# A hybrid decoder layer on 8 cores: three-chunk front, f32r attention scores, and several smaller moves

### Which function is being tuned?

```python
h = rmsnorm(x, norm1_g)                         # x: 1024 prompt tokens, D=1024; 8 requests x 4 new tokens
a_uv, pool_in, qkv, f_raw, z, xbc, dt_raw, gate_raw = split(h @ w_in)
y_a = u * chunk_spatial_mix(va)                 # A: gating inside 128-token chunks
y_b = multiscale_pool(pool_in)                  # B: trailing means over 2/4/8/16 tokens
s   = q @ k.T * HD**-0.5 + cumsum(logf)[q] - cumsum(logf)[k]
y_c = softmax(where(causal, s, -inf)) @ v       # C: forgetting attention, 4 heads of 64
y_d = rmsnorm(ssd_chunked(silu(conv4(xbc)), dt) * silu(z))    # D: Mamba-2 SSD
x   = x + sum_b(sigmoid(gate_b) * (y_b @ w_branch_b)) @ w_out
g, u = conv3(rmsnorm(x) @ w_up)                 # D_FF = 2816
x   = x + (silu(g) * u) @ w_down
return rmsnorm(x), k, v, logf, and the states of every mixer
```

### Which lines change?

- The front has 3 chunks of 344 columns. The blocks k0, k1, xbc0, xbc1 are all done on a chunk before the next one. x arrives in parts (4, 2, 2), each with its own semaphore, from a layout that is contiguous by chunk; the second k block in two halves. VectorE instead of GpSimd adds up the squares of the first chunk. Warm-up products: 28 instead of 14.
- `h_own` is made from the last x chunk instead of from a load of its own.
- The 4 new tokens' v comes from a small f32 product (`vnew`) instead of a ninth full token block.
- Queries and keys are split into f32r hi and lo, and the decay rows are put into the 64 unused partitions of the keys, so that a score is three f32r products with no further addition; VectorE adds the causal mask in PSUM.
- The probabilities are scaled before they are transposed, and the products with V give y transposed, two heads at a time.
- The steps between the gate blocks are reordered; the residual x and the SSD state move at gate steps instead of at the first branch block.
- Seven small outputs are gathered by GpSimd into one tile and stored with one DMA.
- c blocks 137 instead of 150 columns, down blocks 132 instead of 134. The last merge is on VectorE.

```diff
-NCH = 4
+NCH = 3
-WARM_UP = 14
-Y_DVE = 5
+X_PARTS = [4] + [2] * (NCH - 1)
+FIRST = [("k", 0), ("k", 1), ("xbc", 0), ("xbc", 1)]
+WARM_UP = 28
+Y_DVE = 6
...
-_gate_steps += [... [("ssdsy",), ("sc", 0)], [("ssc",)], [("tp", 0), ("dsum",)]]
-for _h in range(1, NH):
-    _gate_steps += [[("pv", _h - 1), ("sc", _h)] + ..., [("stp",)] if _h == 3 else [], [("tp", _h)]]
-_gate_steps += [[("pv", NH - 1), ("spv",)], [], [("yt",)]]
+                ... [("ssdsy",)], [("sc", 0)],
+                [("nm", 0), ("ssc",)], [("tp", 0), ("dsum",)], [("sc", 1)], [("nm", 1), ("sprob",)], [], [("tp", 1)],
+                [("sc", 2)], [("pv", 0), ("nm", 2)], [("tp", 2)], [("sc", 3)], [("stp",), ("nm", 3)], [("tp", 3)],
+                [("pv", 1)], [("spv",)], [("yt",)]]
+_gate_steps[2] = _gate_steps[2] + [("qp",), ("kb", 0), ("kp", 0)]
...
+RESIDUAL_AT = GATE0 + 14
+STATE_AT = GATE0 + 18
...
-            if kind == ("br", 0):
+            if g == RESIDUAL_AT:
+                sp.wait_ge(sem("ssd_y"), 2)
+                sp.wait_ge(sem("ssd_st"), NSLOT)
+                aux_filled(sp, ("hs",))
+                sp.dma_start(x1[:, :, :], a["x_own"][:, :, BEFORE:]).then_inc(sem("ld_res"), 16)
+            if g == STATE_AT:
                 sp.wait_ge(sem("st_prompt"), NH)
                 sp.wait_ge(sem("st_sample"), NH - 1)
                 aux_drained(sp, ("hs",))
                 store(o["ssd"], st_out[:, :, :, :])
-                aux_drained(sp, ("yt",))
-                sp.wait_ge(sem("yD_done"), 2)
-                sp.wait_ge(sem("stored"), 16 * n_stored[0])
-                sp.dma_start(x1[:, :, :], a["x_own"][:, :, BEFORE:]).then_inc(sem("ld_res"), 16)
...
-        def keys():
+        def first_blocks():
             for c in range(NCH):
-                for b in range(2):
-                    if c == 0:
-                        weights_split(pe, GI["k", b])
-                    chunk_of(GI["k", b], c)
-                    if b == 0 and c in (1, 2):
-                        sum_of_squares(c - 1)
+                for kind in FIRST:
+                    if c == 0 and kind == ("k", 1):
+                        pe.wait_ge(sem("k1_lower"), 1)
+                    elif c == 0:
+                        weights_split(pe, GI[kind])
+                    chunk_of(GI[kind], c)
+                    if kind == (("xbc", 1), ("xbc", 0), ("k", 1))[c]:
+                        sum_of_squares(c)
...
+        def new_values(g):
+            ...
+            for k in range(KD):
+                r = slice(k % NQUAD * QUAD, k % NQUAD * QUAD + QUAD)
+                last = part(aux(job)[r, 0:VW], h_own[:, k, BEFORE:BEFORE + QUAD], raw_of(g)[:, k, :], k < NQUAD, k >= NQUAD)
...
         def scores(h):
-                part(aux(job)[:, :], q_o[r, b, O_OWN:O], kT[r, b, keys], True, False)
-                last = part(aux(job)[:, :], sel[:, SEL_ADD + h * P:SEL_ADD + (h + 1) * P], kb[:, keys], False, half == 0)
-                if half == 1:
-                    last = part(aux(job)[:, 512 - P:512], ident, const("attneg"), False)
+                part(aux(job)[:, :], q_hi[:, h, :], k_hi[:, keys], True, False)
+                part(aux(job)[:, :], q_hi[:, h, :], k_lo[:, keys], False, False)
+                part(aux(job)[:, :], q_lo[:, h, :], k_hi[:, keys], False, True).then_inc(sem("aux_full"), 1)
...
-        def probs_v(h):
+        def probs_v(b):
             for j in range(NSLOT):
-                last = part(ps_y[:, h * HD:(h + 1) * HD], prT[:, j * P:(j + 1) * P], V[:, j, h * HD:(h + 1) * HD],
-                            j == 0, j == NSLOT - 1)
+                for i in range(2):
+                    h = 2 * b + i
+                    last = part(ps_y[i * HD:(i + 1) * HD, b * P:(b + 1) * P], V[:, j, h * HD:(h + 1) * HD],
+                                prT[:, i, j * P:(j + 1) * P], j == 0, j == NSLOT - 1)
...
+        def query_lower():        # VectorE; ScalarE's query_upper copies q_z to q_hi
+            sig(v.tensor_tensor(q_lo[:, :, :], q_z[:, :, :], q_hi[:, :, :].bitcast(F32), ALU.subtract), "q_parts")
+        def key_lower(h):         # VectorE; ScalarE's key_upper(h) copies kT to k_hi
+            sig(v.tensor_tensor(k_lo[r, :], kT[r, h // 2, 0:SEQ], k_hi[r, :].bitcast(F32), ALU.subtract), "k_parts")
+        def key_rows(h):
+            sig(v.tensor_copy(k_hi[r, :], kb[0:64, 0:SEQ]), "k_rows")
+            sig(v.tensor_copy(k_lo[r.start:r.start + 2 * NH, :], kb[LO_ROWS:BROWS, 0:SEQ]), "k_rows")
+        def scale_probs(h):
+            sig(v.tensor_scalar(pr[h % 2][:, :], pr[h % 2][:, :], stat[:, h, 5:6], None, ALU.mult), "pr_scaled")
```

More of the change, by code:

```diff
@@ L99 @@
 FAR = NSLOT - 2
+_SMO = [("ssd_conv", 6 * 2 * CV), ("pool", 2 * 2 * PH), ("k_new", 2 * NQ), ("chunk_v", 2 * NQ), ("logf", NH), ("logf_new", NH)]
+SMO, SMON = {}, 0
+for _n, _w in _SMO:
+    SMO[_n] = slice(SMON, SMON + _w)
+    SMON += _w
 CST, CSTN = {}, 0
@@ L163 @@
 STEPS_AT.setdefault(GI["up", 0, 0], []).append(("sum2",))
+RESIDUAL_AT = GATE0 + 14
+STATE_AT = GATE0 + 18
 def aux_jobs():
-    jobs = [("sum", c) for c in range(NCH + 1)] + [("rcol",)]
+    jobs = [("sum", c) for c in range(NCH)] + [("rcol",), ("vnew",)]
     for g in range(NG):
@@ L187, in proj_jobs @@
 def proj_jobs():
-    jobs = [("k", b, c) for c in range(NCH) for b in range(2)]
+    jobs = [g + (c,) for c in range(NCH) for g in FIRST]
     for g in GROUPS:
-        if g[0] == "k":
+        if g in FIRST:
             pass
@@ L195, in proj_jobs @@
         elif g[0] == "v":
-            jobs += [("v", j) for j in range(NSLOT + 1)]
+            jobs += [("v", j) for j in range(NSLOT)]
         elif g[0] == "br":
@@ L329, in decoder_layer @@
     r2c.close()
+    r2d = ExitStack()
+    for n in range(2):
+        sb(r2d, f"ext_kept_too{n}", [P, XW + CV])
+    sb(r2d, "xT_kept", [P, 2, XW])
+    k_odd = [sb(r2d, f"k_odd{n}", [P, SEQ], F32R) for n in range(2)]
+    sb(r2d, "b_rest", [P, 2 * (XW - SEQ)])
+    k_even = [sb(r2d, f"k_even{n}", [P, SEQ], F32R) for n in range(2)]
+    q_hi = sb(r2d, "q_hi", [P, NH, P], F32R)
+    r2d.close()
     r2e = ExitStack()
@@ L480, in _ @@
         load_w(0)
[L481 to L486, removed]
+        sp.dma_start(pv[:, 0:KD], a["pv"][:, 0:KD]).then_inc(sem("ld_g1"), 16)
+        for part in range(X_PARTS[0]):
+            load_x(0, part)
+        sp.dma_start(raw_of(1)[:, 0:HALF, :], a["wstream"][1][:, 0:HALF, :]).then_inc(sem("ld_k1"), 16)
+        sp.dma_start(raw_of(1)[:, HALF:, :], a["wstream"][1][:, HALF:, :]).then_inc(sem(f"ld_w{RAW[1]}"), 16)
         load_w(2)
-        load_x(2)
-        load_x(3)
         load_w(3)
-        load_x(NCH)
+        load_x(1, 0)
+        load_x(1, 1)
+        load_x(2, 0)
+        load_x(2, 1)
+        sp.dma_start(pv[:, KD:], a["pv"][:, KD:]).then_inc(sem("ld_pv"), 16)
         sp.dma_start(cst[:, :], a["cst"]).then_inc(sem("ld_cst"), 16)
@@ L623, in values @@
             w, w_rest = part_of(w_hi, g), part_of(w_lo, g)
-            for n in range(NSLOT + 1):
-                tok = slice(0, P) if n == 0 else slot(n - 1)
+            for n in range(NSLOT):
+                tok = slot(n)
                 job = ("v", n)
@@ L797, in ssd_sample @@
                 part(ps_y[r, at:at + NQ], xdt[0:NQ, j - FAR, h, :], mTs[:, h, :], False, False)
+            for h in range(NH):
+                r, at = slice(64 * (h % 2), 64 * (h % 2) + 64), (h // 2) * O
                 last = part(ps_y[r, at:at + NQ], h0T[:, h // 2, r], CTe[:, h, :], False)
@@ L806, in scores @@
         def scores(h):
[L807 to L810, removed]
+            pe.wait_ge(sem("q_parts"), 1)
+            pe.wait_ge(sem("k_parts"), h + 1)
+            pe.wait_ge(sem("k_rows"), 2 * (h % 2 + 1))
+            k_hi, k_lo = key_parts(h)
             for half in range(2):
@@ L949, in _ @@
                 weights_loaded(pe, g)
-            elif kind[0] != "k":
+            elif kind not in FIRST:
                 weights_split(pe, g)
-            if kind == ("k", 0):
-                keys()
+            if kind == FIRST[0]:
+                first_blocks()
+            elif kind in FIRST:
+                pass
             elif kind[0] == "xbc":
@@ L1010, in split_hi @@
             g = GI[kind]
+            if kind == ("k", 1):
+                for n, loaded, done in ((0, (sem("ld_k1"), 16), "k1_upper"), (HALF, (sem(f"ld_w{RAW[g]}"), 16), "hi_ready")):
+                    act_e.wait_ge(*loaded)
+                    k = slice(n, n + HALF)
+                    sig(sc.activation(part_of(w_hi, g)[:, k], raw_of(g)[:, k], ACT.Copy), done)
+                return
             weights_loaded(act_e, g)
@@ L1027, in square @@
             x = x_chunk(c)[0]
-            act_e.wait_ge(sem(f"ld_x{c}"), 16)
+            for part in range(X_PARTS[c]):
+                act_e.wait_ge(sem(f"ld_x{c}_{part}"), 16)
             if c >= 1:
@@ L1031, in square, with square_first @@
             sig(sc.activation(sq[:, :, 0:x.shape[2]], x, ACT.Square), "sq_done")
+        def square_first(n):
+            x = x_chunk(0)[0]
```

(111 more changed lines are left out.)

437 lines of the change are left out of this document (247 added, 190 removed).

### What does the profiler show before the change?

How to read it: one execution, slowest core, us unless ns; L and a number is a source line. 1 busy time by engine, 2 the same in 40 slices (tenths; PEclk the granted TensorE clock), 3 DMA queues, 4 the chain that set the end, 5 groups by cost and what they waited for, 6 DMA issues and landing times.

```text
span 427.1 us, 8027 instructions; the slowest of 8 cores (417.8 to 427.1 us)
## 1 busy us (share of the span) xinstructions
PE 403.6 (94%) x3257; PEld 383.4 (90%) x3257; DVE 180.7 (42%) x425; ACT 148.7 (35%) x322; POOL 75.7 (18%) x129
## 2 busy tenths in 40 slices
PE   5889899899999899999999999799999999999994
PEld 4789899799999899986788889699999999999993
DVE  1787474784014662314532211322466665640002
ACT  3956232143268522421332224203533333331110
POOL 1342678211003360000000000622000000000011
PEclk9799999999999999995999999989999999999999
DMA  7859310232008663792443439597888888888861
GB/s 174 236 156 323 133 51 26 74 120 80 0 26 294 188 215 141 158 175 76 145 134 120 135 114 289 162 338 273 270 302 292 264 299 293 288 273 284 290 209 51
DMA packets 29035, 79.78 MB, mean 187 GB/s; under 512 B 4836, under 2 KB 11112, under 8 KB 28872
## 3 DMA queue, kind: packets, MB, share of 16 engines
q1 hardware_dynamic: 28568, 78.55, 57.2%
q0 software_dynamic: 288, 0.53, 0.7%
q10 hardware_dynamic: 144, 0.21, 0.1%
HBM read 78.05 MB, written 1.23 MB: 186 GB/s over the span
## 4 chain that ended last, share of the span: by engine, by line
PE 79%; DMA 9%; ACT 5%; DVE 4%; issue 2%; SPq 1%; POOLq 0%; POOL 0%; ACTq 0%
PE ps_pj L573 35%; PE ps_pj L979 9%; PE ps_pj L555 6%; PE ps_aux L561 6%; PE ps_pj L556 6%; DMA x_in<-in_xT 6%; PE ps_pj L557 6%; PE ps_pj L916 3%; PE ps_y L561 3%; DMA w_raw<-in_wstream 2%; DVE h_lo L1317 1%; DMA out_ssd<-st_out 1%; PE ps_pj L907 1%; PE ps_aux L739 1%; PE ps_st L561 1%
## 5 line engine op out<-in xcount | busy, mean ns | idle before, releaser
L573 PE MATMUL ps_pj<-h_own,w_raw 128*128 128x134 f32 (+1 forms) x672 | 85.0, 283 | 2.3 <-ACT zs L1081 1.5
L573 PEld LDWEIGHTS ps_pj<-h_own,w_raw 128*128 128x128 f32 x672 | 81.5, 193 | 4.4 <-issue 4.3
L573 PE MATMUL ps_pj<-h,w_raw 128*128 128x134 f32 x704 | 81.0, 277 | 0.0
L573 PEld LDWEIGHTS ps_pj<-h,w_raw 128*128 128x128 f32 x704 | 80.9, 189 | 0.0
L555 PE MATMUL ps_pj<-h_hi,w_hi 128*128 128x258 f32 (+1 forms) x208 | 61.9, 298 | 9.8 <-DVE h_lo L1317 6.8
L556 PE MATMUL ps_pj<-h_lo,w_hi 128*128 128x258 f32 (+1 forms) x208 | 59.6, 287 | 0.0
L557 PE MATMUL ps_pj<-h_hi,w_lo 128*128 128x258 f32 (+1 forms) x208 | 59.6, 287 | 0.0
L555 PEld LDWEIGHTS ps_pj<-h_hi,w_hi 128*128 128x128 f32 x208 | 40.2, 194 | 12.3 <-issue 7.3
L979 PE MATMUL ps_pj<-acts,w_raw 128*128 128x134 f32 x352 | 40.7, 277 | 0.0
L979 PEld LDWEIGHTS ps_pj<-acts,w_raw 128*128 128x128 f32 x352 | 40.5, 189 | 0.0
L556 PEld LDWEIGHTS ps_pj<-h_lo,w_hi 128*128 128x128 f32 x208 | 40.3, 194 | 0.1
(11 more groups left out here) (274 smaller groups left out, 546.8 us busy)
## 6 DMA issues: line engine op xcount, KB each, us to landing
w_raw<-in_wstream SPq DMA_DIRECT2D x132, 512.0 KB, 4.9
x_in<-in_xT SPq DMA_DIRECT2D x3, 1032.0 KB, 10.3
w_raw<-in_w_v SPq DMA_DIRECT2D x1, 1056.0 KB, 9.1
x_in<-in_xT SPq DMA_DIRECT2D x2, 516.0 KB, 8.2
h_own<-in_x_own SPq DMA_DIRECT2D x1, 600.0 KB, 13.1
cst<-in_cst SPq DMA_DIRECT2D x1, 540.0 KB, 14.0
x<-in_x_own SPq DMA_DIRECT2D x1, 536.0 KB, 6.3
out_y<-h SPq DMA_DIRECT2D x1, 335.0 KB
```

What stands on the lines that cost most here:

```text
L573: last = mm(dst, raw_of(g)[:, k, :], x[:, k, :], start=k == 0, stop=k == KD - 1)
```

### How long did it take before?

| | before |
|---|---|
| time, median of 3 | 432.08 us |
| span of the profiled execution, slowest core | 427.1 us |
| TensorE busy | 403.6 us (94%) |
| VectorE / ScalarE / GpSimd busy | 180.7 / 148.7 / 75.7 us |
| TensorE granted clock, mean of the stretches 0-20, 180-200, 200-225 us | 0.83, 0.83, 0.93 |
| the same, 20-180 and 300-415 us | 1.00 |
| TensorE busy in 0-20, 20-40, 40-60, 60-80 us | 13.80, 18.02, 18.78, 18.88 us |
| DMA share of the slices from 300 us on | 8 tenths |

### Faster or slower?

The kernel now needs 8.4% less time.

| | before | after |
|---|---|---|
| time, median (lowest to highest) | 431.98 us (430.55 to 432.53) | 394.74 us (394.17 to 394.83) |
| ratio, 95% interval | | 0.9157 (0.9127 to 0.9187) |
| span of the profiled core | 427.1 | 391.9 |
| spans of the eight cores | 417.8 to 427.1 | 389.6 to 391.9 |
| TensorE busy | 403.6 | 380.3 |

The time before is now the median of four executions. The page after shows one part of the gain: on the profiled core TensorE's clock is at nine tenths or more in every slice but the last. These are its first line, TensorE's busy tenths and its granted clock.

A forecast was written before the change was run, and what follows sets the result against it. The prediction took TensorE's work and the waits ending on it as the bound. Gains summed to 23 us, less 1 us lost, so 432.1 - 22 gave 410 us, range 403 to 419.

The forecast's parts named there:

- TensorE sets the pace: Whole kernel: TensorE is busy 403.6 of 427.1 us, so only work taken off it and waits ending on it count.
- Front: TensorE waits 6.8 us for VectorE's h_lo because a chunk feeds only two weight blocks; four blocks give 5 us back: Front: with four blocks per chunk every h_lo serves twice as many products, cutting TensorE's 6.8 us wait; 5 us back.
- Fewer, wider f32r products, 1 us: Front: f32r products come every 0.12 us at 258 columns; six groups with 24 fewer products each give about 1 us.
- The new tokens' values, 1.8 us: New tokens' values: 24 products, 2.9 us, become eight f32 ones in four overlapping column strips; 1.8 us back.
- Scores, 8 us: Scores: a head's 3.18 us becomes six f32r products, 1.4 us; three heads give 5.3 us, the first 3; about 8.
- Products with V in two column halves, 3 us: Products with V: still 64 instructions, now on 64-column halves of two heads that can overlap; 3 us.
- The residual no longer blocks the weights, 3 us: Weight queue: residual's load no longer holds it behind out_ssd (5.79 us), so TensorE's 3.0 us wait for w_raw goes.
- Narrower products, 1 us: Narrower products were counted as giving 1 us.
- Against it 1 us for more warm-up and for splitting keys and queries: Counter-term: fourteen more warm-up products may delay the first real one, and ScalarE and VectorE split keys and queries; 1 us lost.
- the first head's 3 us: Part of the scores term: the first head, 6.52 us at half clock with four small products included, gives 3 us.

### Why the prediction had the direction and missed the size

The change made the kernel 37 us faster (431.98 to 394.74), and the forecast was 410 (403 to 419). Most of what it listed came true; what it lacked was TensorE's clock, a right reading of the waits at the front, and several smaller moves. The main cause of the measured outcome is that TensorE has less work, idles less and, on the profiled core, keeps the full clock from its first real product to its last. Of the profiled cores' 35.2 us, 1.1 were won before the first real product, 12.4 in the front, 16.0 among the gate blocks and small steps, 4.9 in the branch blocks and 0.8 behind them. Putting parts back alone cost 7.1 us (the f32 scores), 9.1 us (the residual's load and the state's store in the weight queue), 4.4 us (the first chunk's additions on GpSimd) and 3.8 us (two weight blocks per chunk, with the other engines fitted and no overlap with GpSimd).

- *TensorE sets the pace.* Right: 380.3 of 391.9 us busy after.
- *Front: TensorE waits 6.8 us for VectorE's h_lo because a chunk feeds only two weight blocks; four blocks give 5 us back.* The step that failed in its reading and in its cause. Of the 6.8 us, 4.7 were one wait ahead of the first product, for the first h_lo, where no number of blocks could hide it, and the new kernel fills that time with 28 warm-up products and starts its first real one at 10.1 us instead of 11.2. Only 2.1 us lay between the products. Four blocks were nevertheless worth 3.8 us in the time. And h_lo itself had been slow: in the old kernel one of 258 columns took 0.48 us alone and up to 2.14 us, and the eight of chunk 1 took 6.34 us, while GpSimd was adding squares; the eight of the last chunk, with GpSimd idle, took 3.30 us.

```profile
17.01 2.41 POOL L1769 TENSOR_TENSOR V<-sq 128x1032 f32<-128x1032 f32 x1 [14.23 <-ACT sq L1031]
...
17.56 6.34 DVE L1317 SCALAR_TENSOR_TENSOR h_lo<-x_in,pv,h_hi 128x258 fp32r<-128x258 f32 x8 [1.20 <-ACT h_hi L1024]
```

That GpSimd is the cause was tested in the new kernel: with the additions beside h_lo its front ended 3.4 us later in the mean of the cores, and with two blocks per chunk 6.6 us later (in the whole time 4.4 and 4.7 us). The change moved the first chunk's additions to VectorE, for which the forecast had no term. What this was worth in the old kernel was not measured there.

- *The front in all.* It shrank by 12.4 us on the profiled cores, where 7.8 were counted for this step and the next two. TensorE idled for 5.4 us between the old front's first and last product (2.1 for h_lo, 1.0 for kT, 1.8 that no release explains) and for 1.3 us in the new one; the first twenty products at half clock, which no term had, cost some 2 us (0.215 us from start to start instead of 0.12).
- *Fewer, wider f32r products, 1 us.* Right by the distances from start to start: 576 at 0.120 us are 69.1, 432 at 0.157 are 67.8. It was not tried alone.
- *The new tokens' values, 1.8 us.* Right by the same measure: 24 products at 0.12 us, 2.9, became 1.1 us.
- *Scores, 8 us.* Right: 7.1 us when the f32 products were put back, 3.18 to 1.39 us a head; the first head of the old kernel had moreover run at half clock.
- *Products with V in two column halves, 3 us.* Right in size: 7.6 us busy became 3.9. It was not tried alone.
- *The residual no longer blocks the weights, 3 us.* The right mechanism, mis-sized. The branch blocks shrank by 4.9 us on the profiled cores, to 15.0 to 15.1 us on all cores from 16.0 to 22.4; put back into the new kernel, the old order cost 9.1. The forecast took the idle time of 3.0 us and left out the half clock behind it. In the run with the load and the store put back, the queue waited 6.7 us for the store, TensorE idled 5.0 us and then ran at 1.2 GHz for some 6.8 (0.83 over 20 us); it varies by core (15.6 to 23.8 us for the branch blocks), while the slowest core is what is timed.
- *Narrower products, 1 us.* The down blocks took 0.7 us less; the narrower c blocks were not measured alone.
- *Against it 1 us for more warm-up and for splitting keys and queries.* No such loss was found: with 14 warm-up products the kernel took 395.6 us, within the error of 394.7, and TensorE waited 0.2 us for the scaled probabilities and nowhere for the splits. But a wait that no term had came in: 1.5 us for the tile R, with the clock at 0.66 to 0.72 over the 5 us behind it on three of eight cores, whose own-token stage took 1.6 us longer than the others'.
- *A term that was not there: the clock.* The old profiled core lacked some 9 us of full clock (at 9 to 16, 193 to 203 and 278 to 282 us), the new one none. Only the first head's 3 us of it were counted. The Trainium skill's page "TensorE: Matmul & The Clock Gate", Part 1, says that the throttled state is the default and that activity releases it. The trace of the kernel with the load and the store put back agrees: 0.83 over 20 us on a core that had idled, 1.00 on one that had not. Idle time in the profile does not explain all of it, though: over 188 to 203 us the old core counts as busy for all 15.00 us and had 0.67. And the price depends on what follows: the 3.3 us of idle time and the slow start with 14 warm-up products came to only 0.9 us in the end, within the error.
- *Other moves without a term.* Four products on 4 rows and four on 128 rows, issued in turn, took 0.10 us a record, and 0.04 when grouped, as the change also does. Grouping them alone made the old kernel 2.9 us faster: 1.0 by their own time, and the rest goes with the clock, which stayed full on four of eight cores there. Two waits of the old kernel among the blocks behind the front, 1.5 and 0.9 us, are gone too; which move removed them was not tried.

The parts are not a sum, as each was taken back from the full change and they share waits. How much of the front's gain is the earlier arrival of x in parts was not tried alone.

### What carries over to other kernels?

Before a total of waits is priced, look at where they stand: 4.7 of 6.8 us stood ahead of the first product. Price a stall on TensorE with the half-clock stretch behind it, on every core and not on one alone, and take off what later waits would absorb: the profile's clock by stretch gives the one (5.0 us of idle time led to 9.1), the waits behind it the other (3.3 us led to 0.9). When an instruction's duration varies for one shape (0.48 to 2.14 us), look at what another engine does at that moment before thinking of buffers or order. And keep a wait for a store's completion out of the queue that feeds the weights.

### What did the runs show of the hardware?

GpSimd's additions stretch VectorE's instructions that read two tensors from SBUF: eight h_lo of 344 columns took 3.98 us alone and 9.94 us beside GpSimd, a split of 1024 columns 1.23 and 3.48 us; the largest of the additions took 3.20 us alone and 3.2 to 4.0 beside VectorE. The Trainium skill's page "GPSIMD Engine Reference", section 1 (Specifications), says that GpSimd shares its SBUF interfaces with VectorE and contends with VectorE's instructions that have two SBUF inputs; these traces agree, for `tensor_tensor` (the split) and `scalar_tensor_tensor` (h_lo) alike.

In the old kernel, 16 records of products of 4 columns took 1.64 us from the first start to what followed, 0.10 each, where 4-row and 128-row operands alternate, and 0.66 us, 0.04 each, in two groups of one kind.

TensorE's granted clock fell in stretches in which the profile counts TensorE as busy throughout: 0.67 over 188 to 203 us of the old kernel (15.00 of 15.00 us busy), 0.72 over 140 to 145 us on core 3 of the new one (5.00 of 5.00 us busy).
